# Seven small re-orderings in a four-layer fp32 kernel whose engines all run handwritten instruction lists

## The chip, the cores and the metric

The kernel runs on one core of a Trainium2 chip. The metric is the device time of one execution in microseconds (us), taken as the median over several runs. One core has a matrix engine (TensorE, PE in the profile; its weight loads are PEld), a vector engine (VectorE, DVE), a scalar engine (ScalarE, ACT), a general one (GpSimd, POOL) and SyncE (SP), which here only issues transfers. Each engine runs its own list of instructions in order and waits on semaphores for the others.

## The reference

Two blocks run one after the other on one sequence of 256 tokens of width 1024, all in fp32. Cut to the parts that matter here:

```python
def hybrid_layer(x, c, ...):                      # twice, l = 0, 1
    mod = jax.nn.silu(c) @ ada_w + ada_b          # six modulation vectors of 1024
    sh_m, sc_m, gt_m, sh_f, sc_f, gt_f = split(mod, 6)
    h = rms_norm(x, norm_mix) * (1 + sc_m) + sh_m
    (aq, ak, av, bq, ..., cqkv, cz, ca, cb) = split(h @ w_in)
    o_a = banded_attention(apply_rope(aq), apply_rope(ak), av, A_WINDOW, sinks)
    o_b = nsa_mixer(...)                          # compressed, selected and window branches
    o_c = gated_delta_net(cqkv, ca, cb, cz, ...)  # conv, silu, l2norm of q and k, decays, scan over chunks
    x = x + gt_m * (concat([o_a, o_b, o_c]) @ w_out)
    h = rms_norm(x, norm_ffn) * (1 + sc_f) + sh_f
    gate, up = split(h @ w_gate_up, 2)
    return x + gt_f * ((jax.nn.silu(gate) * up) @ w_down)

def second_block(x, ...):                         # one "even" and one "odd" layer
    for layer in range(2):
        h = rmsnorm(x, attn_norm[layer])
        # even: two attentions with a relative bias (rel_bias through t5_bucket), the
        #       second over the keys that an index score selects; odd: dilated mixture
        x = x + mixed @ w_o[layer]
        h = rmsnorm(x, ffn_norm[layer])
        x = x + conv_ffn(h, w_up[layer], conv_w[layer], conv_b[layer], w_down[layer])
    return rmsnorm(x, final_norm)
```

## The kernel before

**The GEMMs.** Activations lie as channels x tokens in SBUF. Each fp32 GEMM is made of three products of a faster type: weights and activations are each split into a high and a low part, and `three` multiplies w_hi·x_hi, w_hi·x_lo and w_lo·x_hi into one accumulator (L656 to L658). Weights come in chunks of 2 MB (128 x 4096 fp32). SP loads each into one of three slots of `ring` (L535); ACT copies a half of it to `w_hi` (`high`, L1448, 128 x 2048); DVE subtracts and writes `w_lo` (`low`, L1964); PE waits for the `w_lo` of the half before its first product. A half has a running number; `AHEAD` is how many buffers of `w_hi` there are.

**The order.** There is no scheduler. The body of each engine is written out by hand, and for every stage the pieces of small work (rope, attention, norms, softmax) are woven between the halves of the weights. So the order in which calls stand in an engine's function is the order in which it works, and an instruction that waits holds all behind it.

**The places that are touched**, in the order of the program:

- *Input stage* of the hybrid layers (l = 0, 1; about 82 to 125 us in layer 0, the same rows 426 us later in layer 1). ACT evacuates the GEMM's tiles (`rows_of`), applies silu after the convolution (`conv_silu`) and makes the `w_hi` of the next halves. DVE (`input_columns`) makes `w_lo` (`lows`), rope (`rope(l, t)`: L2092 to L2094, cos and sin products of one channel tile and of its rotation) and the l2norm of q and k (`unit_rows`: L2056 to L2061, which needs a square root from ACT, L1565). PE makes the rotations (`rotate`, L843), and from the third tile on each waits for the rope two tiles earlier (`rope_done`), whose bank it overwrites.
- *Mixing stage*. SP's list holds the six ada chunks, the two chunks of `w_out`, and in layer 0 a small vector load and a copy of `bias_dram`, replicated over the partitions, into `bias_wide` in DRAM (L599, 4096 rows of 384 elements, 6 MB written). After it come the chunks of `w_gu`. Here each load of a chunk waits for the slot (`acc_ready`). In the last part of this stage PE runs the delta net's scan over chunks (L952 to L969), and ACT and DVE make the halves of `w_out` between the scan's steps (`late_high`).
- *Down projection* `dn0` of layer 0. PE runs `part_sum(j, part)`: 33 products on one half of 128 x 1408. Between them stand the modulations of layer 1 (`modulations`, L773: four multiplies onto one column each), where `NEXT_ADA` says ahead of which j. The sums that the later of these read are made by POOL (`weigh`, L2652 and L2654), which starts the next vector only once an earlier modulation has been read (`mod_ready`).
- *Even layer*. Attention is done in units u: PE makes scores, DVE `logits(u)` (L1993: bias added and the maximum), ACT `exps(u)` (L1479), PE transposes the result (`transposes`, L800), ACT copies it to `pT` (`copy_pt`, L1490), PE multiplies by the values (`values`, L813). Between the units stand the halves of the input GEMM, and at the end `out_part(b, j, k0, k1, parts)`, pieces of the output GEMM. DVE also picks the largest index scores (`highest`) there.

## Time and profile before

| | us |
|---|---|
| median of 3 runs | 1584.33 |
| lowest and highest | 1584.12, 1587.38 |
| the profiled execution's own time | 1584.12 |
| its span in the trace | 1582.1 |

| engine | busy us | share of the span |
|---|---|---|
| PE | 1491.2 | 94% |
| PEld | 1419.4 | 90% |
| DVE | 1010.9 | 64% |
| ACT | 811.6 | 51% |
| POOL | 294.3 | 19% |

The span is what the trace covers from the first to the last instruction; the profiled execution lasted 2.0 us longer than it. A share of 94% is an average over the whole program. Matmuls are pipelined, so a busy PE is not PE at its peak. Of the chain of waits that ended last, PE holds 80% of the span, DVE 8% and ACT 7%; on PE the three lines of products (L656 to L658) have 23%, 22% and 22%. The page has also the clock that was granted to TensorE, 1.0 being full speed (2.4 GHz) and 0.5 the lower level (1.2 GHz); its mean over the execution was 0.977.

### The profile page before, as it was taken

How to read it: one execution, taken by the hardware profiler on the slowest of the kernel's cores; microseconds unless marked ns; L12 is line 12 of the kernel's file. 1: busy time of each engine (PE TensorE's matmuls, PEld its weight loads, DVE VectorE, ACT ScalarE, POOL GpSimd, SP SyncE). 2: the span in 40 equal slices, each digit the busy share in tenths (PEclk: the TensorE clock that was granted, in tenths of full speed). 3: DMA queues.
4: the chain of work that ended last, by engine and by line, in shares of the span. 5: the costliest groups of instructions: out<-in, count | busy, mean ns of one | idle time of the engine just before them, and what ended most of it. 6: DMA issues, size and time to landing. Idle time of an engine off the chain costs nothing.

```text
span 1582.1 us, 29674 instructions
## 1 busy us (share of the span) xinstructions
PE 1491.2 (94%) x12380; PEld 1419.4 (90%) x12380; DVE 1010.9 (64%) x1342; ACT 811.6 (51%) x1319; POOL 294.3 (19%) x190
## 2 busy tenths in 40 slices
PE   6999988999989999889999998979999999899997
PEld 2997878999889877889999997879999998899997
DVE  1685457876657844576546577657885655677854
ACT  3774365443347544544434455456754456566642
POOL 0002203997900022058000001100000001000000
PEclk8999999999999999999999999989999999999999
DMA  9455665764544365165535542244535543344442
GB/s 387 167 198 214 224 207 213 256 257 182 227 169 180 122 260 213 55 237 189 190 141 192 213 161 107 107 160 160 199 140 183 200 157 140 128 160 165 174 155 92
DMA packets 31925, 287.92 MB, mean 182 GB/s; under 512 B 3079, under 2 KB 11559, under 8 KB 12488
## 3 DMA queue, kind: packets, MB, share of 16 engines
q1 hardware_dynamic: 27400, 267.42, 45.6%
q0 software_dynamic: 2304, 16.78, 2.9%
q10 hardware_dynamic: 2112, 2.15, 0.4%
q8 instruction: 84, 1.38, 0.3%
q14 instruction: 25, 0.20, 0.0%
HBM read 285.23 MB, written 7.39 MB: 185 GB/s over the span
## 4 chain that ended last, share of the span: by engine, by line
PE 80%; DVE 8%; ACT 7%; issue 3%; POOL 1%; DMA 1%; SPq 0%; DVEq 0%; ACTq 0%
PE bank L656 23%; PE bank L657 22%; PE bank L658 22%; DVE w_lo L1964 2%; ACT w_hi L1448 2%; PE bank L969 1%; PE bank L800 1%; PE bank L759 1%; PE bank L952 1%; PE bank L967 1%; PE bank L813 1%; PE bank L773 1%; PE bank L735 1%; PE bank L788 1%; DMA ring<-ada 1%
## 5 line engine op out<-in xcount | busy, mean ns | idle before, releaser
L656 PE MATMUL bank<-hi_T,w_hi 128*128 128x256 f32 x2184 | 630.6, 289 | 30.4 <-DVE h_lo L1949 17.0
L658 PE MATMUL bank<-hi_T,w_lo 128*128 128x256 f32 x2184 | 624.7, 286 | 0.0
L1964 DVE TENSOR_TENSOR w_lo<-ring,w_hi 128x2048 fp32r<-128x2048 f32 (+1 forms) x226 | 508.3, 2256 | 180.5 <-ACT w_hi L1448 178.7
L657 PE MATMUL bank<-h_lo,w_hi 128*128 128x256 f32 x2056 | 588.8, 286 | 0.0
L1448 ACT ACTIVATE w_hi<-ring 128x2048 fp32r<-128x2048 f32 (+1 forms) x226 | 391.7, 1734 | 262.9 <-PE bank L658 242.7
L656 PEld LDWEIGHTS bank<-hi_T,w_hi 128*128 128x128 f32 x2184 | 426.6, 195 | 36.6 <-issue 30.0
L658 PEld LDWEIGHTS bank<-hi_T,w_lo 128*128 128x128 f32 x2184 | 426.3, 195 | 0.0
L657 PEld LDWEIGHTS bank<-h_lo,w_hi 128*128 128x128 f32 x2056 | 402.2, 196 | 0.4 <-issue 0.2
L656 PE MATMUL bank<-act_hi,w_hi 128*128 128x256 f32 x704 | 200.0, 284 | 5.7 <-DVE w_lo L1964 5.7
L657 PE MATMUL bank<-act_lo,w_hi 128*128 128x256 f32 x704 | 199.2, 283 | 0.0
L658 PE MATMUL bank<-act_hi,w_lo 128*128 128x256 f32 x704 | 199.2, 283 | 0.0
L656 PEld LDWEIGHTS bank<-act_hi,w_hi 128*128 128x128 f32 x704 | 135.1, 192 | 6.7 <-DVE w_lo L1964 6.7
L657 PEld LDWEIGHTS bank<-act_lo,w_hi 128*128 128x128 f32 x704 | 135.1, 192 | 0.0
L658 PEld LDWEIGHTS bank<-act_hi,w_lo 128*128 128x128 f32 x704 | 135.1, 192 | 0.0
L2625 POOL TENSOR_TENSOR arena<-arena,rec 128x512 f32<-128x512 f32 (+1 forms) x16 | 25.8, 1611 | 578.2 <-DVE rec L2009 578.2
L2654 POOL TENSOR_TENSOR pT<-pT,arena 128x512 f32<-128x512 f32 x48 | 100.2, 2087 | 3.8
L2589 DVE SCALAR_TENSOR_TENSOR arena<-bank,v,arena 128x254 f32<-128x254 f32 (+1 forms) x176 | 72.8, 476 | 38.7 <-ACT arena L1900 38.5
L2647 POOL TENSOR_TENSOR arena<-arena,c_silu 128x512 f32<-128x512 f32 x64 | 91.7, 1462 | 8.7 <-DMA arena<-ada 8.3
L657 PE MATMUL bank<-mix_lo,w_hi 128*128 128x256 f32 x256 | 72.4, 283 | 0.0
L656 PE MATMUL bank<-w_hi,hi_T 128*128 128x256 f32 (+2 forms) x240 | 69.7, 290 | 0.0
L657 PE MATMUL bank<-w_lo,hi_T 128*128 128x256 f32 (+2 forms) x240 | 68.5, 286 | 0.0
L658 PE MATMUL bank<-w_hi,h_lo 128*128 128x256 f32 (+2 forms) x240 | 68.3, 285 | 0.0
(268 smaller groups left out, 1923.9 us busy)
## 6 DMA issues: line engine op xcount, KB each, us to landing
ring<-w_gu SPq DMA_DIRECT2D x22, 2048.0 KB, 7.8
ring<-w_dn SPq DMA_DIRECT2D x32, 1408.0 KB, 6.1
ring<-w_up SPq DMA_DIRECT2D x22, 2048.0 KB, 7.9
ring<-ada SPq DMA_DIRECT2D x16, 2048.0 KB, 9.0
ring<-w_mix SPq DMA_DIRECT2D x11, 2048.0 KB, 8.2
arena<-ada POOLq DMA_DIRECT2D x16, 1024.0 KB, 6.8
ring<-even_in SPq DMA_DIRECT2D x8, 2048.0 KB, 7.8
ring<-odd_in SPq DMA_DIRECT2D x6, 2048.0 KB, 7.9
```

The costliest lines, as they stand in the source:

```text
L656: nc.tensor.matmul(out, wh, xh, start=start, stop=False)
L657: nc.tensor.matmul(out, wh, xl, start=False, stop=False)
L658: return nc.tensor.matmul(out, wl, xh, start=False, stop=stop)
L735: last = nc.tensor.matmul(bank[:, 7, 0:S], const("ones"), h[:, k, :], start=(k == 0), stop=(k == KT - 1))
L759: last = nc.tensor.matmul(bank[rows, 7, 0:S], c_wide[:, k, :], w[:, k, half * S:half * S + S], start=k < 4, stop=k >= 4, tile_position=(0, ...
L773: last = nc.tensor.matmul(bank[:, 7, at:at + 1], sums_m[:, t * P:t * P + P], ones, start=True, stop=True)
L1448: nc.scalar.activation(w_hi[:, u % AHEAD, 0:size], ring[:, slot, part * size:(part + 1) * size], ACT.Copy)\
L1964: V.tensor_tensor(w_lo[:, n % SLOTS, at], ring[:, n % SLOTS, at], w_hi[:, u % AHEAD, 0:size].bitcast(F32), ALU.subtract).then_inc(w_lo_rea ...
L2589: V.scalar_tensor_tensor(out=cv[:, b, half, shift:S], in0=bank[:, 2 * b + half, 0:S - shift], scalar=cw[:, tap, at], in1=cv[:, b, half, sh ...
L2625: ins = G.tensor_tensor(out, out, along(rec[:, b, :], w), ALU.mult)
L2647: ch.mark(G.tensor_tensor(ada_late[:, k:k + 1, :], ada_late[:, k:k + 1, :], along(c_silu[:, k:k + 1], CH), ALU.mult))
L2654: last = G.tensor_tensor(out, out, ada_late[:, k, :], ALU.add)
```

## The change

Seven places change. No arithmetic, no buffer and no semaphore is added or taken away: calls change places. The lines of the program after the change are one lower in number from the mixing stage's loads on.

1. `NEXT_ADA` and `down`: in `dn0` the modulation 12 stands behind `part_sum(0, 1)` and `part_sum(1, 1)`, and 13 ahead of j = 3. Before, 12 and 13 stood together ahead of these two.
2. SP, layer 0: the vector load, the wait for `tab_out` and the copy to `bias_wide` stand ahead of the loads of `w_out`.
3. PE, even layer: the four channel tiles of `out_part(0, 2, ...)` that stood ahead of `transposes(u0 + 7)` now stand behind it.
4. ACT, input stage of both hybrid layers: `high(u0 + 7 + AHEAD)` stands ahead of `rows_of(l, 1)` and `conv_silu(l, 2)`.
5. ACT, even layer: `exps(u0 + 7)` stands ahead of `copy_pt(u0 + 6)`.
6. DVE, input stage of both hybrid layers: `unit_rows` and half 12's `w_lo` stand ahead of rope 0 and 1, half 13's ahead of rope 2 and 3.
7. DVE, even layer: the first quarter of `highest` and the next `w_lo` stand ahead of `logits(u0)`, the second quarter ahead of `recip(u0)`.

```diff
-    NEXT_ADA = (1, 1, 5, 7)
+    NEXT_ADA = (1, 3, 5, 7)
...
-                load_phase(f"out{l}", w_out[l], 0, full)
                 if l == 0:
                     sp.dma_start(v2[:, :, :], vec2).then_inc(vec2_in, 16)
 
                     sp.wait_ge(tab_out, 16)
                     sp.dma_start(bias_wide, bass.AP(tensor=bias_dram.tensor, offset=0,
                                                     ap=[[BIAS_W, 32], [0, P], [1, BIAS_W]])).then_inc(wide_out, 16)
+                load_phase(f"out{l}", w_out[l], 0, full)
                 load_phase(f"gu{l}", w_gu[l], 4, full)
...
-                        modulations(m, m + NEXT_ADA.count(j))
+                        modulations(m, m + 1)
 
                 pe.wait_ge(hidden_ready, done - 5)
                 part_sum(0, 0)
                 part_sum(1, 0)
-                next_modulation(1)
                 pe.wait_ge(hidden_ready, done)
                 part_sum(0, 1)
                 part_sum(1, 1)
+                next_modulation(1)
...
                 out_part(0, 1, 0, 6, (1,))
-                out_part(0, 2, 0, 4, (0,))
                 transposes(u0 + 7)
-                out_part(0, 2, 4, 6, (0,))
+                out_part(0, 2, 0, 6, (0,))
                 values(u0 + 7)
...
+                high(u0 + 7 + AHEAD)
                 rows_of(l, 1)
                 conv_silu(l, 2)
-                high(u0 + 7 + AHEAD)
...
+                exps(u0 + 7)
                 copy_pt(u0 + 6)
-                exps(u0 + 7)
                 copy_pt(u0 + 7)
...
                 log_decays(l)
+                unit_rows(l)
+                lows(12, 13)
                 rope(l, 0)
                 rope(l, 1)
-                lows(12, 13)
-                unit_rows(l)
+                lows(13, 14)
                 rope(l, 2)
                 rope(l, 3)
-                lows(13, 14)
...
+                highest(0, 0, 4)
+                low(h0 + 10 + AHEAD)
                 dve.wait_ge(bias_in, 16)
                 logits(u0)
-                highest(0, 0, 4)
-                low(h0 + 10 + AHEAD)
+                highest(0, 4, 8)
                 recip(u0)
-                highest(0, 4, 8)
```

DVE in the input stage of layer 0, before. `cn` and `sg` are the tables and the scratch of rope, `gt_copied` says that ACT has laid out q and k as tokens x channels, `g_fun` that ACT's functions are done.

```order
L2092 TENSOR_TENSOR sg<-arena,cn 128x256 [waits rot_ready,gemm_freed]
L2093 TENSOR_TENSOR sg<-bank,cn 128x256
L2094 TENSOR_TENSOR arena<-sg 128x256 [waits dve_chain]
L2092 TENSOR_TENSOR sg<-arena,cn 128x256 [waits rot_ready,gemm_freed,rope_done]
L2093 TENSOR_TENSOR sg<-bank,cn 128x256
L2094 TENSOR_TENSOR arena<-sg 128x256 [waits dve_chain]
L1964 TENSOR_TENSOR w_lo<-ring,w_hi 128x2048 [waits w_hi_ready,rope_done]
L2056 RECIPROCAL small<-small 128x16 [waits g_fun]
L2057 TENSOR_SCALAR small<-small 128x8 [waits dve_chain]
L2059 TENSOR_TENSOR arena<-pT,small 128x1024 [waits gt_copied,dve_chain]
L2060 TENSOR_TENSOR arena<-pT,small 128x1024
L2061 TENSOR_TENSOR arena<-arena,small 128x1024 [waits dve_chain]
```

The same place after the change:

```order
L2055 RECIPROCAL small<-small 128x16 [waits g_fun]
L2056 TENSOR_SCALAR small<-small 128x8 [waits dve_chain]
L2058 TENSOR_TENSOR arena<-pT,small 128x1024 [waits gt_copied,dve_chain]
L2059 TENSOR_TENSOR arena<-pT,small 128x1024
L2060 TENSOR_TENSOR arena<-arena,small 128x1024 [waits dve_chain]
L1963 TENSOR_TENSOR w_lo<-ring,w_hi 128x2048 [waits w_hi_ready]
L2091 TENSOR_TENSOR sg<-arena,cn 128x256 [waits rot_ready,gemm_freed]
L2092 TENSOR_TENSOR sg<-bank,cn 128x256
L2093 TENSOR_TENSOR arena<-sg 128x256 [waits dve_chain]
L2091 TENSOR_TENSOR sg<-arena,cn 128x256 [waits rot_ready,gemm_freed,rope_done]
L2092 TENSOR_TENSOR sg<-bank,cn 128x256
L2093 TENSOR_TENSOR arena<-sg 128x256 [waits dve_chain]
```

Rope of tiles 0 and 1 has moved behind the five instructions of `unit_rows` and the `w_lo` of half 12.

SP in the mixing stage of layer 0, before (a row is one chunk, or several in a row; `acc_ready` frees the ring's slot):

```order
L535 DMA ring<-ada 128x4096 [waits acc_ready] x3
L535 DMA ring<-w_out 128x4096 [waits acc_ready] x2
L596 DMA v<-vec 128x384
L599 DMA bias_wide<-bias_dram 4096x1x384 [waits tab_out]
L535 DMA ring<-w_gu 128x4096 [waits acc_ready]
```

And after:

```order
L535 DMA ring<-ada 128x4096 [waits acc_ready] x3
L595 DMA v<-vec 128x384
L598 DMA bias_wide<-bias_dram 4096x1x384 [waits tab_out]
L535 DMA ring<-w_out 128x4096 [waits acc_ready] x2
L535 DMA ring<-w_gu 128x4096 [waits acc_ready]
```

The copy to `bias_wide` has moved ahead of both loads of `w_out`, which lie in the same queue.

ACT at the end of the even layer's attention, before, from `exps(u0 + 6)` on (`mix_hi_woven` is the high part of the attention's output):

```order
L1479 ACTIVATE arena,sums<-arena,negm 128x128 x3
L1740 ACTIVATE mix_hi_woven<-mix 128x512 [waits o_evac]
L1490 ACTIVATE pT<-bank 128x512 [waits pv_done,trans_ready]
L1479 ACTIVATE arena,sums<-arena,negm 128x256 [waits logits_done]
L1479 ACTIVATE arena,sums<-arena,negm 128x256 x3
L1490 ACTIVATE pT<-bank 128x512 [waits pv_done,trans_ready]
```

And after:

```order
L1478 ACTIVATE arena,sums<-arena,negm 128x128 x3
L1739 ACTIVATE mix_hi_woven<-mix 128x512 [waits o_evac]
L1478 ACTIVATE arena,sums<-arena,negm 128x256 [waits logits_done]
L1478 ACTIVATE arena,sums<-arena,negm 128x256 x3
L1489 ACTIVATE pT<-bank 128x512 [waits pv_done,trans_ready] x2
```

The copy to `pT` of unit 6 now stands behind the four exponentials of unit 7.

## Rows read from the trace of the kernel before

**Rows 1.** Timeline, PE, start of layer 1; in brackets the idle time before.

```profile
464.20 0.55 PE L656 MATMUL bank<-hi_T,w_hi 128*128 128x256 f32 x1 [4.22 <-DVE h_lo L1949]
```

**Rows 2.** Timeline, PE, even layer: its longest idle time among the units.

```profile
967.53 0.38 PE L788 MATMUL bank<-arena 64*128 64x128 f32 x2 [3.31 <-ACT arena L1473]
```

**Rows 3.** Windows: length, busy us (x instructions) of PE, PEld, DVE, ACT, POOL; PEclk.

```profile
464.00:470.00 6.00, 5.80 (x28) 5.83 (x29) 6.00 (x14) 2.75 (x6) 0.00 (x0) 0.53 0.01 3
966.00:972.00 6.00, 4.47 (x31) 3.95 (x32) 4.06 (x7) 3.26 (x6) 2.25 (x1) 0.72 0.01 3
```

**Rows 4.** Timeline, ACT and DVE, input stage of layer 0: start, length, engine, instruction.

```profile
100.50 0.31 ACT L1565 ACTIVATE small<-small,cn 128x16 f32<-128x16 f32 x1
103.26 2.29 DVE L1964 TENSOR_TENSOR w_lo<-ring,w_hi 128x2048 fp32r<-128x2048 f32 x1 [0.49 <-ACT w_hi L1448]
105.47 0.25 DVE L2056 RECIPROCAL small<-small 128x16 f32<-128x16 f32 x1
109.50 0.42 DVE L2092 TENSOR_TENSOR sg<-arena,cn 128x256 f32<-128x256 f32 x1
111.99 2.29 DVE L1964 TENSOR_TENSOR w_lo<-ring,w_hi 128x2048 fp32r<-128x2048 f32 x1
```

**Rows 5.** Timeline, PE, same stage.

```profile
104.51 1.02 PE L843 MATMUL bank<-arena,cn 128*128 128x256 f32 x4
```

**Rows 6.** Timeline, SP's queue, mixing stage of layer 0.

```profile
179.67 10.39 SPq L535 DMA_DIRECT2D ring<-w_out  x2
190.58 0.62 SPq L599 DMA_DIRECT2D bias_wide<-bias_dram  x1
200.32 9.84 SPq L535 DMA_DIRECT2D ring<-w_gu  x1
```

**Rows 7.** Tile ring, SP's queue, window 200 to 201: the one w_gu transfer.

```profile
DMA to landing us min/median/max: 27.6/27.6/27.6
```

**Rows 8.** Timeline, ACT and PE, last level of the mixing stage, layer 0.

```profile
202.15 1.90 ACT L1448 ACTIVATE w_hi<-ring 128x2048 fp32r<-128x2048 f32 x1
206.06 0.49 PE L969 MATMUL bank<-arena 128*128 128x128 f32 x3
```

**Rows 9.** Timeline, ACT and PE, last units of the even layer.

```profile
1025.24 0.60 ACT L1490 ACTIVATE pT<-bank 128x512 f32<-128x512 f32 x1 [0.90 <-PE bank L800]
1030.71 0.19 ACT L1479 ACTIVATION_READ_ACCUMULATOR arena<-arena,negm 128x1 f32 x1
1027.48 0.33 PE L813 MATMUL bank<-pT,arena 128*64 128x128 f32 x2
1028.83 0.39 PE L656 MATMUL bank<-mix_hi_woven,w_hi 128*128 128x256 f32 x1 [0.70 <-DVE negm L1996]
1033.13 1.10 PE L800 MATMUL bank<-cn,arena 128*128 128x128 f32 x8 [0.44 <-POOL arena L2625]
1035.40 1.09 PE L813 MATMUL bank<-pT,arena 128*64 128x128 f32 x16 [0.46 <-ACT pT L1490]
```

**Rows 10.** Timeline, DVE, first units of the even layer.

```profile
949.61 0.75 DVE L1993 SCALAR_TENSOR_TENSOR arena<-bank,small,arena 128x512 f32<-128x512 f32 x1
954.19 2.29 DVE L1964 TENSOR_TENSOR w_lo<-ring,w_hi 128x2048 fp32r<-128x2048 f32 x1
959.59 2.29 DVE L1964 TENSOR_TENSOR w_lo<-ring,w_hi 128x2048 fp32r<-128x2048 f32 x1
```

**Rows 11.** Timeline, PE, POOL and DVE, down projection of layer 0.

```profile
404.63 0.39 PE L656 MATMUL bank<-act_hi,w_hi 128*128 128x256 f32 x1 [1.75 <-DVE w_lo L1964]
447.57 0.28 PE L773 MATMUL bank<-cn,pT 128*128 128x1 f32 x2
394.12 1.27 POOL L2652 TENSOR_TENSOR pT<-arena 128x512 f32<-128x512 f32 x1 [6.70 <-PE bank L773]
430.81 7.94 POOL L2654 TENSOR_TENSOR pT<-pT,arena 128x512 f32<-128x512 f32 x4
400.44 4.14 DVE L1964 TENSOR_TENSOR w_lo<-ring,w_hi 128x1408 fp32r<-128x1408 f32 x1 [0.99 <-ACT w_hi L1448]
```

## The prediction, made before the changed kernel ran

> **What bounds the kernel now.** I read the page first. PE is busy for 94% of the span and holds 80% of the chain that ended last, DVE 8% and ACT 7%. So PE's own list sets the time, and another engine counts only where PE stands idle for it. Reordering adds no work to PE; each edit is worth the idle time that it opens or closes on PE. The second view was PE's timeline, for the idle time in brackets and what ended it. The largest are the norms' (4.22 us at the start of layer 1, [rows 1]) and 3.31 us among the units of the even layer [rows 2]. The third was the windows behind such idle times. Behind the 4.22 us the granted clock was 0.53 over 6 us, where PE ended 28 products; behind the 3.31 us it was 0.72 over 6 us [rows 3]. Thus an idle time of over 3 us costs a second time: 6 x (1 - 0.53) = 2.8 us in the first place, 6 x (1 - 0.72) = 1.7 us in the second. Then I followed, for each edit, the timeline of the engine on which it lies to the next thing that PE waits for.
>
> **Input stage, both layers (DVE's rope behind `unit_rows`, ACT's `high` moved up): 2 x +4.1 us.** In layer 0 ACT ends the square root that `unit_rows` needs at 100.50 + 0.31 = 100.8 [rows 4]. Before, DVE made rope 0 and 1 and half 12's `w_lo` while it waited for that. Now `unit_rows` stands first, so DVE idles up to 100.8, then needs for it 109.50 - 105.47 = 4.0 us (its start to the next rope): 104.9. The `w_lo` takes 105.47 - 103.26 = 2.2: 107.1. A pair of ropes takes 111.99 - 109.50 = 2.5, so rope 0 is done at about 108.35 and rope 1 at 109.6. PE rotates tiles 2 and 3 in the group at 104.51 [rows 5]; the one for tile 3, in its second half, started at about 104.8 and now waits for rope 1, to 109.6. That is +4.8. Behind it, small waits of half a us, like the 0.49 in brackets in [rows 4], partly vanish, since DVE has done part of its work early; I give back 0.7, an estimate. Moving one `w_hi` (it takes less than its `w_lo`, 2.2) ahead of two evacuations delays PE by at most that much, earlier in the same stage, and the wait that follows swallows it: nothing. Bounds for each layer: 0 (all hidden) and +7.0 (4.8 + 2.2). I take +4.1, as each step has its row and PE's list has only the rotation next.
>
> **SP's copy to `bias_wide` ahead of `w_out`: +3.9.** SP issued the two loads of `w_out` from 179.67 on, over 10.4 us, and the copy at 190.58 [rows 6]. The `w_gu` chunk was issued at 200.32, 9.7 us behind the copy, and landed 27.6 us after its issue [rows 7], with SP held 9.84 us in issuing it. The copy writes 6 MB in pieces of 1.5 KB, and what comes behind it in the queue waits. Now the copy goes out at the level ahead of `w_out`, at about 179.67 - 10 = 169.7 to 170.5, and `w_out` 0 is issued 9.2 us behind it, about as `w_gu` was before. So it lands at 179.67 + 27.6 = 207.3. Before, ACT made its `w_hi` at 202.15; now at 207.3 to 209.2. PE's scan step at 206.06 stood 2.0 us behind the end of that `w_hi` [rows 8], but its own evacuations are only part of the 2.0; it starts between 209.2 and 211.2, and I take 210.0: +3.9. Bounds: 0 if the load passes the copy, +6 if the copy takes longer beside the ada loads than it took there. Layer 1 has no such copy.
>
> The Trainium skill, page "DMA: Bandwidth & Descriptors", section "Queues, rings and completion order", says that each DMA engine consumes a queue's descriptors in ring order, but that data descriptors carry no barrier, so that a later one may finish first. The 27.6 us agrees with the first half. By the second half alone this term would be 0, and it is one of the rivals below.
>
> **End of the even layer (`exps(u0 + 7)` ahead of `copy_pt(u0 + 6)`, `transposes` moved up): +2.4.** ACT's exponentials of unit 7 end at 1030.71 + 0.19 = 1030.9. The copy of unit 6 (0.60) now comes behind them: 1031.5. On PE `values(u0 + 6)` waits for that copy; it started at 1027.48 and will start at 1031.5, +4.0. Between it and `values(u0 + 7)` at 1035.40 stood three waits, 0.70, 0.44 and 0.46 [rows 9]; all three end before PE now gets there (the third since a whole channel tile now covers the copy of unit 7). 4.0 - 1.6 = +2.4. Bounds 0 and +4.0.
>
> **First units of the even layer (`highest` ahead of `logits(u0)`): +1.0.** DVE's `logits(u0)` goes back from 949.61 by a quarter of `highest` and one `w_lo`, 3.2 + 2.2 = 5.4, to 955.0: between 949.61 and the `w_lo` at 954.19 stood the logits, 1.4 (0.75 and a second pass over the same width), and that quarter [rows 10]. Unit 0 itself is wanted late by PE, but ACT's exponentials and evacuations move behind, and with them the next `w_hi`. I follow it to the `w_lo` at 959.59, which then starts at about 960.6. PE's scores at 967.53 come 1.0 later, while the 3.31 us idle ahead of them splits up [rows 2]. Bounds 0 and +5.4; I take the lower part since the same two DVE pieces come out again behind.
>
> **Down projection, the modulations: -0.6.** PE had an idle time of 1.75 at 404.63, waiting for a `w_lo` that took 4.14 us beside POOL's multiplies, which began at 394.12, when both modulations had been read. The same subtraction of a full half, 1.45 times as wide, takes 2.29 [rows 4] (the 1.75, the 4.14 and POOL's start: [rows 11]). With modulation 12 behind 66 products, of 6 x 0.53 / 28 = 0.114 us each at full clock [rows 3], say 0.12, POOL begins 8 us later and this `w_lo` is free of it. But POOL's chain has a due time: its last adds end at 430.81 + 7.94 = 438.75, now 446.8, and PE reads them for modulation 15, at 447.57 before. So PE can gain only to about 447.0: -0.6. Bounds: -3.9 (the 1.75 and, as an estimate, 2.1 for a second wait of the same kind, if POOL catches up) and +4 (if POOL and DVE hold each other at new places and PE waits for POOL).
>
> **Sum.** 8.2 + 3.9 + 2.4 + 1.0 - 0.6 = +14.9.
>
> **The clock: +6.6.** New idle times of some 4 us are four: one in each input stage (4.1), at the scan (3.9) and at `values(u0 + 6)` (4.0), all above the 3.31 behind which the clock fell. Each then costs 1.7 to 2.8, middle 2.2. I count three: in one input stage the two short waits may already lie in a slow stretch, and few products follow there. 3 x 2.2 = 6.6, in all +21.5. The profiled execution took 1584.12, so 1605.6; the median stands 0.2 above it, which I leave out.
>
> **The rivals.**
> - *The waits come but the clock stays*: 1584.1 + 14.9 = 1599.0. For it: PE has single small matmuls inside these waits. Against: [rows 1 to 3].
> - *The load passes the copy*: no 3.9, and no 2.2 of clock behind it: 1599.5. For it: 16 engines share the transfer. Against: 27.6 us [rows 7].
> - *Half of the delays are hidden* by slack that I have not seen, at about half the sum and no clock: 1584.1 + 7.5 = 1591.6. Against: the waits were followed one by one to PE.
> - *More than the forecast*: PE waits for POOL at modulation 15 (+4), and all four idle times slow the clock (+2.2): 1611.8.
> - *Faster*: in `dn0`, DVE and POOL no longer hold each other, worth 3.9, and the other edits cost nothing: 1584.1 - 3.9 = 1580.2. It decides the sign only if the other terms together stay under 3.9, which is less than one of the two input stages. For it: 4.14 against 2.29 [rows 4, 11]. Against: POOL's chain ends as late as PE needs it.
> - *No change*: 1584.3, if each wait falls into slack.
>
> **How the numbers follow.** Forecast 53%, with its own range 1600 to 1611; clock stays 15%; load passes 8%; half hidden 9%; more 6%; faster 5%; no change 4%. A difference under 0.2% (3 us) can't be told from none. Faster 0.05, same 0.04, slower 0.91. For the range of 8 in 10 I leave out the two ends and the lower part of the half-hidden case: 1593 to 1611.
>
> **What would show it.** In the changed profile: DVE idle to about 100.8 in the input stage and PE idle some 4.5 us ahead of a rotation, in both layers; the `w_out` transfer at 27 us from issue to landing and PE idle 4 us ahead of L968; PE idle 4 us ahead of L812 for unit 6; modulation 15 within 1 us of where it was relative to the start of `dn0`; and PEclk under 0.75 behind three or more of these. I am wrong if PE's idle time in the input stage stays under 2 us, if `w_out` lands within 20 us, or if `dn0` alone moves by more than 3 us.

## The result and the profile after

The changed kernel takes 1609.06 us in the median of 4 runs (1606.56 to 1612.13), against 1584.38 for the kernel before beside it: a ratio of 1.0156, with a 95% interval of 1.0142 to 1.0170. It is 24.7 us slower. The forecast was 1605.6 with a range of 1593 to 1611.

The page of the changed kernel, its first lines and its chain that ended last:

```profile
span 1608.1 us, 29671 instructions
PE 1499.7 (93%) x12380; PEld 1428.8 (89%) x12380; DVE 1008.6 (63%) x1342; ACT 811.0 (50%) x1319; POOL 293.6 (18%) x190
PE 76%; DVE 7%; ACT 6%; POOL 4%; DMA 3%; issue 3%; SPq 0%; DVEq 0%; ACTq 0%; POOLq 0%
```

PE's share of the chain fell from 80% to 76%; POOL, which had 1%, has 4%, and DMA went from 1% to 3%. So two of the new waits are seen in the chain: one for POOL, one for a transfer. PE's busy time rose by 8.5 us (1491.2 to 1499.7) for the same 12380 matmuls, and the mean granted clock of the execution went from 0.977 to 0.969.

Where the 26.0 us of span went is read from PE's timeline, one execution of each kernel, cut at the start of idle times that both kernels have (the norms', and those ahead of the scan's end):

| stretch, its end in before and after | before, us | after, us | more |
|---|---|---|---|
| start, to 33.55 / 33.35 | 33.55 | 33.35 | -0.2 |
| layer 0, input stage and scan, to 203.67 / 208.78 | 170.1 | 175.4 | +5.3 |
| end of its mixing stage, to 249.55 / 260.38 | 45.9 | 51.6 | +5.7 |
| gate and up GEMM, to 387.86 / 399.64 | 138.3 | 139.3 | +1.0 |
| `dn0`, to 459.98 / 477.19 | 72.1 | 77.6 | +5.4 |
| layer 1, input stage and scan, to 629.76 / 652.33 | 169.8 | 175.1 | +5.4 |
| end of its mixing stage, to 675.63 / 698.21 | 45.9 | 45.9 | 0.0 |
| to the last units of the even layer, 1010.75 / 1033.38 | 335.1 | 335.2 | +0.1 |
| end of the even layer's attention and output, to 1054.63 / 1081.12 | 43.9 | 47.7 | +3.9 |
| the rest, to 1582.1 / 1608.1 | 527.5 | 527.0 | -0.5 |

Not all of the 5.3 us in layer 0 is the change's. The idle time of the first norm, at the start of that stretch, was 5.25 us in this execution and 4.44 in the one of before; it lies ahead of every edit, and kernels below that change nothing ahead of it have 5.25 there too. That is 0.8 us; 4.5 are left.

The input stage of layer 0 in the changed kernel, timeline of DVE and PE (start, length, instruction, in brackets the idle time ahead and what ended it):

```profile
101.75 0.25 DVE L2055 RECIPROCAL small<-small 128x16 f32<-128x16 f32 x1 [0.46 <-ACT small L1564]
105.78 2.28 DVE L1963 TENSOR_TENSOR w_lo<-ring,w_hi 128x2048 fp32r<-128x2048 f32 x1
107.98 0.42 DVE L2091 TENSOR_TENSOR sg<-arena,cn 128x256 f32<-128x256 f32 x1
...
92.61 0.47 PE L827 MATMUL bank<-cn,arena 128*128 128x128 f32 x1 [2.88 <-ACT arena L1646]
109.34 0.67 PE L843 MATMUL bank<-arena,cn 128*128 128x256 f32 x2 [1.71 <-DVE arena L2093]
110.59 0.67 PE L843 MATMUL bank<-arena,cn 128*128 128x256 f32 x2 [0.58 <-DVE arena L2093]
```

Against [rows 4] the order is the one forecast: `unit_rows` waits for the square root and takes 4.03 (101.75 to 105.78), the `w_lo` takes 2.2 (to 107.98), then rope. All of it is 0.9 late. The waits in this stage did not cause that: ACT was already 0.9 late at the table load ahead of the first moved call (83.56, and 82.63 before), and layer 0's first product had started 0.6 late. At 92.61 PE's idle time, for ACT's silu, had grown from 1.09 to 2.88. PE's wait for rope is then only 1.71 + 0.58, not 4.8, because PE itself came 3 us later.

In layer 1 the silu's wait was 2.88 again, and the wait for rope 3.27:

```profile
534.20 0.33 PE L827 MATMUL bank<-cn,arena 128*128 128x128 f32 x1 [2.88 <-ACT arena L1646]
550.93 0.76 PE L843 MATMUL bank<-arena,cn 128*128 128x256 f32 x1 [3.27 <-DVE arena L2093]
```

Timeline of SP's queue at the copy, then of ACT and PE behind it:

```profile
176.09 0.72 SPq L598 DMA_DIRECT2D bias_wide<-bias_dram  x1
184.78 11.08 SPq L535 DMA_DIRECT2D ring<-w_out  x2
...
212.54 1.91 ACT L1447 ACTIVATE w_hi<-ring 128x2048 fp32r<-128x2048 f32 x1 [5.18 <-DMA ring<-w_out]
...
214.99 0.58 PE L969 MATMUL bank<-arena 128*128 128x128 f32 x1 [3.66 <-ACT arena L1605]
```

The tile `ring` in SP's queue, window 184.7 to 184.9, which holds the first of the two loads:

```profile
DMA to landing us min/median/max: 27.7/27.7/27.7
```

27.7 us from issue to landing is what w_gu had in [rows 7] (27.6). ACT stands 5.18 for it, PE 3.66.

`dn0`, timeline of POOL and PE in the changed kernel:

```profile
413.81 2.28 POOL L2651 TENSOR_TENSOR pT<-arena 128x512 f32<-128x512 f32 x1 [14.62 <-PE bank L773]
453.31 8.58 POOL L2653 TENSOR_TENSOR pT<-pT,arena 128x512 f32<-128x512 f32 x4
...
461.95 0.37 PE L773 MATMUL bank<-cn,pT 128*128 128x1 f32 x1 [6.50 <-POOL pT L2653]
```

This wait of 6.50 us, for the sums of modulation 15, is the largest that the change made. In [rows 11] PE came to it at 447.57 without waiting. In return PE's two waits for `w_lo` in this stage, 1.75 at 404.63 [rows 11] and 2.11 at 418.87 in the timeline of before, are gone: 2.6 us more of idle time in all, and 2.8 of the 5.4 are left for the clock. PE's second wait in the kernel before, and DVE's first `w_lo` beside POOL's chain in the changed kernel:

```profile
418.87 0.39 PE L656 MATMUL bank<-act_hi,w_hi 128*128 128x256 f32 x1 [2.11 <-DVE w_lo L1964]
```

```profile
413.32 1.61 DVE L1963 TENSOR_TENSOR w_lo<-ring,w_hi 128x1408 fp32r<-128x1408 f32 x1
```

The windows of the changed kernel behind six of its longer idle times (length, busy us and instructions of PE, PEld, DVE, ACT, POOL, then the granted clock):

```profile
92.60:96.00 3.40, 3.39 (x16) 3.39 (x17) 0.20 (x1) 3.38 (x4) 0.00 (x0) 0.50 0.00 0
215.00:218.00 3.00, 3.00 (x14) 3.00 (x15) 2.46 (x2) 3.00 (x10) 0.00 (x0) 0.50 1.01 431
462.00:468.00 6.00, 6.00 (x28) 6.00 (x29) 0.34 (x2) 0.00 (x0) 0.00 (x0) 0.50 0.02 8
1054.00:1058.00 4.00, 3.95 (x25) 3.78 (x26) 0.42 (x1) 0.00 (x0) 1.70 (x1) 0.64 0.00 0
534.20:537.60 3.40, 3.40 (x29) 3.40 (x30) 0.18 (x1) 3.38 (x4) 0.00 (x0) 1.00 0.00 0
550.90:556.90 6.00, 5.91 (x22) 5.07 (x23) 5.67 (x10) 0.00 (x0) 0.00 (x0) 0.51 0.01 3
```

TensorE stood at its lower level (1.2 GHz) behind the 2.88 us of layer 0, the 3.66 and the 6.50, and for most or part of the window behind 3.27 and 3.88. Behind the same 2.88 us in layer 1 it kept its full clock (29 products in 3.40 us, 16 in layer 0), and fell behind the wait for rope instead. So each input stage has one fall, behind one wait or the other.

### The profile page after: what moved, and what is told of

The parts are those of the page before. It is cut to its first block, busy times and chain, and to the rows that moved or that the text cites. A ratio compares the mean times of both kernels' runs of the same rounds, so it can differ in the third digit from the quotient of the medians.

```text
span 1608.1 us, 29671 instructions
## 1 busy us (share of the span) xinstructions
PE 1499.7 (93%) x12380; PEld 1428.8 (89%) x12380; DVE 1008.6 (63%) x1342; ACT 811.0 (50%) x1319; POOL 293.6 (18%) x190
## 4 chain that ended last, share of the span: by engine, by line
PE 76%; DVE 7%; ACT 6%; POOL 4%; DMA 3%; issue 3%; SPq 0%; DVEq 0%; ACTq 0%; POOLq 0%
PE bank L656 22%; PE bank L657 21%; PE bank L658 21%; ACT w_hi L1447 2%; DMA ring<-w_out 2%; DVE w_lo L1963 2%; POOL pT L2653 2%; PE bank L969 1%; DMA ring<-ada 1%; PE bank L800 1%; PE bank L759 1%; PE bank L813 1%; POOL arena L2646 1%; PE bank L967 1%; PE bank L952 1%
## 5 line engine op out<-in xcount | busy, mean ns | idle before, releaser
L2646 POOL TENSOR_TENSOR arena<-arena,c_silu 128x512 f32<-128x512 f32 x64 | 85.7, 1367 | 9.1 <-DMA arena<-ada 8.7
```

Source lines behind the costliest of these rows:

```text
L2646: ch.mark(G.tensor_tensor(ada_late[:, k:k + 1, :], ada_late[:, k:k + 1, :], along(c_silu[:, k:k + 1], CH), ALU.mult))
```

## The experiments

The times of one kernel spread by a few us: 25 runs of the kernel before gave 1584.19 to 1591.35. Below, "beside it" is the median of the runs of before made on the same chip at the same time. The ratio is not made of the two medians, and may lie 1 to 2 us off their difference; where that matters, both are said.

### DVE's input stage alone

```diff
                 log_decays(l)
+                unit_rows(l)
+                lows(12, 13)
                 rope(l, 0)
                 rope(l, 1)
-                lows(12, 13)
-                unit_rows(l)
+                lows(13, 14)
                 rope(l, 2)
                 rope(l, 3)
-                lows(13, 14)
```

> The kernel before, with only DVE's input stage changed in both hybrid layers (unit_rows and half 12's w_lo ahead of rope 0 and 1). Theory: PE waits for rope before the third rotation, as priced in the prediction, +4.1 in each layer, and since no earlier wait has made PE late, the idle time there is 4.5 to 5 us and the clock falls behind it: +4.1 + 2.2 in each layer, 1596 to 1598. Rival 1: the wait comes but the clock stays: 1592 to 1593. Rival 2: the 10.4 us that the changed kernel lost in its two input stages need ACT's edit too; then this one alone costs under 3 us: 1587 or less.

Measured: 1598.75 (4 runs, 1598.02 to 1598.83), 12.8 above the 1585.99 beside it; ratio 1.0068 (1.0042 to 1.0093). This one edit holds about half of the whole loss (10.8 us by the ratio). Its timeline, PE:

```profile
108.26 0.67 PE L843 MATMUL bank<-arena,cn 128*128 128x256 f32 x2 [3.77 <-DVE arena L2094]
109.51 0.77 PE L843 MATMUL bank<-arena,cn 128*128 128x256 f32 x1 [0.58 <-DVE arena L2094]
```

The rotation that the prediction had at 108.35, with rope 1 at 109.6, starts at 108.26, and the next at 109.51. The steps of the working hold to 0.1 us. The two waits make 4.35 in layer 0, 0.40 of which was there before; in layer 1 the first is 3.77 too, and the slower rotations cover the second. In this execution the stretch of input stage and scan took 176.5 us in layer 0 and 175.1 in layer 1, against 170.1 and 169.8: 6.4 and 5.3 more. In layer 0, 0.8 of it is again the first norm's idle time (5.25), so 1.6 and 1.9 are left for the clock behind the waits. The execution has another 3.2 us at places that the edit does not touch, the ends of the two mixing stages; the last section comes back to it. Rival 2 (under 3 us) is out. Rival 1 (the clock stays, +6 to +7) touches the low end of the interval (+6.7), but not the windows: the 4 us from 108 on have a granted clock of 0.63, those from 542 on 0.57.

### ACT's input stage alone, and both

```diff
+                high(u0 + 7 + AHEAD)
                 rows_of(l, 1)
                 conv_silu(l, 2)
-                high(u0 + 7 + AHEAD)
```

> The kernel before, with only ACT's input stage changed in both hybrid layers (the w_hi ahead of rows_of(l, 1) and conv_silu(l, 2)). The prediction gave it nothing. Theory: PE's wait for the silu grows from 1.09 to 2.9 us, as in the changed kernel, the later wait of 1.07 goes, and the clock falls to the lower level for 3.4 us behind it (0.50 granted there), which costs 1.7: 0.7 + 1.7 in each layer, together +4.8, 1588 to 1590. Rival: 2.9 us are too little to cost clock by themselves, and the fall was tied to what both edits did together: +1.4, 1585.5 to 1586.5.

Measured: 1590.91 (10 runs), 4.9 above what stood beside it; ratio 1.0026 (1.0015 to 1.0037). The prediction had nothing here. The view of PE's timeline shows the wait:

```profile
92.08 0.33 PE L827 MATMUL bank<-cn,arena 128*128 128x128 f32 x1 [2.88 <-ACT arena L1647]
```

2.88 instead of 1.09 + 1.07 is only 0.7 more idle time in each layer. The clock fell behind it in both layers (granted 0.67 and 0.55 over the 3.4 us from 92.1 and from 520.3 on). But the trace shows only about 1.3 us more in each input stage and scan, first norm left out, so 0.6 for the clock where the theory had 1.7. Another 1.6 us lie at the end of layer 1's mixing stage; that the edit caused those is not shown. Then both edits of the stage:

> The kernel before, with DVE's and ACT's input stage both changed in both hybrid layers. Alone they cost 12.8 (DVE's) and 4.9 (ACT's), 17.7 if they add up. Theory: they overlap, since what ACT's edit makes PE late (2.88 of idle time and the slow clock behind it) is taken from PE's wait for rope, as the changed kernel's trace has it (1.7 to 3.3 there instead of 3.77): +10 to +11. Rival: they add, +17 to +18, and the overlap in the changed kernel came from other edits.

Measured: 1597.49 (4 runs, 1594.53 to 1599.99), 11.6 above the 1585.86 beside it; ratio 1.0069 (1.0046 to 1.0092). They overlap, as the theory had it, though with 11.6 against 10 to 11. Both together cost no more than DVE's alone (12.8; the intervals of the ratios overlap). In layer 0 PE waits 2.89 and then 3.28 instead of 3.77; in layer 1 it waits 2.89 and then only 0.54 and 0.58. The windows behind the 2.89 and behind the wait for rope, layer 0 and then layer 1:

```profile
91.80:95.20 3.40, 3.36 (x29) 3.36 (x30) 0.23 (x1) 3.38 (x4) 0.00 (x0) 1.00 0.00 0
108.60:112.60 4.00, 3.94 (x13) 3.06 (x14) 3.93 (x6) 0.00 (x0) 0.00 (x0) 0.50 0.00 0
524.80:528.20 3.40, 3.40 (x16) 3.40 (x17) 0.17 (x1) 3.38 (x4) 0.00 (x0) 0.50 0.00 0
541.50:545.50 4.00, 3.39 (x23) 2.99 (x24) 3.29 (x4) 1.71 (x1) 0.00 (x0) 1.00 0.02 4
```

Again one fall in each layer: where the clock falls behind the first wait, PE comes so late to the rope that the second is short and costs none.

### The copy to `bias_wide`

The copy ahead of the loads, alone (edit 2 of the change):

> The kernel before, with only SP's copy to bias_wide moved ahead of the loads of w_out in layer 0. Theory: w_out 0 lands 27 to 28 us after its issue, PE idles 3.7 us for it in the scan and loses clock behind that: +5.7 as in the changed kernel between the scan and the end of the mixing stage, 1589.5 to 1590.5. Rival: the move of earlier stages by some us put the copy beside other transfers; alone it lands sooner and costs the 3.9 of the prediction without clock, 1588, or nothing, 1584.

Measured: 1591.19 (10 runs), 5.2 above what stood beside it; ratio 1.0029 (1.0017 to 1.0040). The landing took 27.3 us, so the rival that it lands sooner is out. PE waited 2.50 for it, not the 3.7 of the theory: in this execution the clock had fallen already behind an old idle time of 1.48 at 205.88 (granted 0.52 over the 6 us from there, 1.00 before), so PE came later. Wait and clock together are as forecast, their split is not.

Then the same copy at the same time from another queue:

```diff
                     exps(u0 + lv + 1)
+                    if l == 0 and lv == 2:
+                        act.dma_start(bias_wide, bass.AP(tensor=bias_dram.tensor, offset=0,
+                                                         ap=[[BIAS_W, 32], [0, P], [1, BIAS_W]])).then_inc(wide_out, 16)
                     if lv >= 5:
```

> The kernel before, with the copy to bias_wide issued on ACT's DMA queue behind the exponentials of level 2 of the scan (about 171 us in the trace of before), thus at the time at which the changed kernel issues it from SP, and no longer in the queue of the w_out loads. Theory (order in the queue holds the load): w_out 0 lands within 10 to 15 us of its issue, in time for its w_hi at 202, and the kernel is within 1 us of before. Rival (the copy holds the DMA engines whoever issued it): w_out 0 lands after 25 us or more and the kernel loses the same 5 us as bias_first.

Measured: 1586.42 (10 runs) against 1586.54; ratio 1.0002 (0.9989 to 1.0015). The tile `ring` in SP's queue, window 180 to 200:

```profile
L535 SPq DMA_DIRECT2D ring<-w_out x2: 327/328/328, 180.5 to 190.6; - x2
DMA to landing us min/median/max: 11.0/12.8/14.6
```

Issued at 170.0, the copy now took 46.4 us to land, and the two loads of `w_out` 11.0 and 14.6 instead of 27: they overtook it. Each slowed the other: without a copy beside them the loads took 7.8 and 8.6 in the kernel before, and the copy took 32.5 there. But what held the load for 27 us was standing behind the copy in the same queue. The Trainium skill, page "DMA: Bandwidth & Descriptors", section "Queues, rings and completion order", says that descriptors are consumed in ring order on each engine, and that SP and ACT have rings of their own. Both halves agree with the 27.3 and the 11.0 to 14.6.

### The modulations of `dn0`

Edit 1 of the change, alone:

> The kernel before, with only the modulations 12 and 13 of the down projection moved back. The prediction had -0.6 here, the changed kernel lost 5.4 us in that stage: PE waited 6.5 us for POOL ahead of modulation 14 or 15. Theory: POOL restarts 8 us later and its chain is no shorter (48 us against 44.6), because DVE's w_lo now falls on its adds; PE waits about 6 us and then runs 4 us or so at the lower clock: +5 to +6, 1589 to 1590.5. Rival: the 48 us come from where DVE's pieces happened to lie after the earlier delays; alone POOL needs 44.6 and the wait is under 3 us: 1584 to 1586.

Measured: 1592.83 (10 runs), 6.8 above what stood beside it; ratio 1.0037 (1.0025 to 1.0049), somewhat more than forecast. PE waits 6.50 here as in the changed kernel, and POOL's chain takes 48.1 us (405.04 to 453.11) here too, so its length does not come from the delays of earlier stages, which was the rival. Then the same kernel with products that nothing uses in PE's wait:

```diff
+            def keep_busy(calls, at=5):
+                for _ in range(calls):
+                    nc.tensor.matmul(bank[:, at, 0:S], const("rot"), const("cos"), start=True, stop=True)
...
                         if m == ADA_L:
                             pe.wait_ge(mod_read, 2)
+                        if j == 7:
+                            keep_busy(11, 0)
                         modulations(m, m + 1)
```

> mod_late with eleven products of fp32 constants (some 5.6 us of PE, into an unused bank) in the idle time of 6.5 us ahead of the last modulation of the down projection. They compute nothing that is used. mod_late is 6.8 slower than before; this run splits that into the wait and the clock. Theory: the wait for POOL stays, the clock behind it stays at 1.00, and it is 2 to 4 us faster than mod_late: +3 to +5 against before. Rival: the products delay nothing and give nothing back, since the slow stretch behind the wait has another cause: +6.8.

Measured: 1590.16 (10 runs), 4.3 above the 1585.86 beside it; ratio 1.0022 (1.0012 to 1.0032). The 6 us behind the wait, first in the kernel with the wait alone, then with the products:

```profile
453.00:459.00 6.00, 5.83 (x27) 5.83 (x28) 0.34 (x2) 0.00 (x0) 0.11 (x1) 0.50 0.04 16
```

```profile
452.40:458.40 6.00, 6.00 (x51) 6.00 (x51) 0.34 (x2) 0.88 (x1) 0.00 (x0) 1.00 0.03 14
```

Same work, same wait for POOL, 27 matmuls against 51. So of the 6.8 us about 2.5 are clock and 4.3 are the wait, less the waits that went (by the ratios 5.9, 2.4 and 3.5). The two kernels were not run beside each other; each is taken against its own runs of before, and their intervals overlap, so the clock's share rests on the windows more than on the times.

The third run moved the two modulations the other way:

```diff
+                next_modulation(1)
                 part_sum(0, 0)
                 part_sum(1, 0)
-                next_modulation(1)
```

> The kernel before, with the modulations 12 and 13 of the down projection moved the other way, ahead of its first part_sum (0, 0). PE idles 1.1 us there anyway, waiting for a w_lo, and POOL idles 6.7 us until they are read, so POOL restarts some 4 us earlier. Theory: DVE and POOL then hold each other at other places; the idle times of 1.75 and 2.11 on PE shrink by a part, -1 to -2: 1583 to 1585 beside a before of 1585 to 1586. Rival: the stand-off only moves, and PE waits for other w_lo as long: no change.

Measured: 1593.75 (5 runs), 7.9 above the 1585.86 beside it; ratio 1.0046 (1.0032 to 1.0060). Both theory and rival were wrong. PE and DVE of this kernel:

```profile
392.50 0.34 PE L773 MATMUL bank<-cn,pT 128*128 128x1 f32 x1 [5.79 <-DVE act_lo L1983]
...
388.21 3.51 DVE L1964 TENSOR_TENSOR w_lo<-ring,w_hi 128x1408 fp32r<-128x1408 f32 x1 [0.95 <-ACT w_hi L1448]
391.64 0.68 DVE L1983 TENSOR_TENSOR act_lo<-arena,act_hi 128x512 fp32r<-128x512 f32 x1
392.24 0.15 DVE L2348 TENSOR_TENSOR mod<-bank,v 128x8 f32<-128x8 f32 x1
```

The modulation waits for `mod_read`, that is for DVE to have read the older ones from the same bank (L2348). DVE reads them behind a `w_lo` and `act_lo`, at 392.24. The theory had followed POOL's side of the handshake and not this one. Earlier is as bad as later here, for another wait.

### The even layer

Edits 3 and 5, the end of the attention:

> The kernel before, with only the end of the even layer changed (exps(u0 + 7) ahead of copy_pt(u0 + 6) on ACT, the whole channel tile behind transposes(u0 + 7) on PE). Theory: PE waits 3.9 us ahead of values(u0 + 6), three waits of together 1.6 go, and the clock behind it costs something over 1: +3.5 as in the changed kernel's trace, 3 to 4 slower than the runs of before beside it. Rival: no clock is lost, +2.3.

Measured: 1590.36 (5 runs), 3.8 above the 1586.54 beside it; ratio 1.0033 (1.0019 to 1.0047). PE's timeline has the wait of the working ([rows 9]: 1031.5 against 1027.48, +4.0):

```profile
1033.75 0.33 PE L813 MATMUL bank<-pT,arena 128*64 128x128 f32 x2 [3.88 <-ACT pT L1489]
```

With 1.6 of old waits gone that leaves 2.3, and 1.5 of the 3.8 for the clock, within the theory. The interval of the ratio begins at +3.0 us (0.0019 x 1586), so the rival at +2.3 is out.

Edit 7, the first units:

> The kernel before, with only DVE's first units of the even layer changed (a quarter of highest and a w_lo ahead of logits(u0)). Theory: nothing. In the changed kernel the stage's idle times moved (3.31 ahead of scores became 1.16 there and 3.27 ahead of the transposes) and their sum with the clock behind stayed the same: within 0.5 us of the runs of before. Rival, the prediction's step: +1.0 as units are handed on later, seen as a shift of PE behind unit 2 by 1 us.

Measured: 1586.68 (10 runs) against 1586.54; ratio 1.0006 (0.9996 to 1.0017). No change that can be measured. PE of this kernel:

```profile
962.12 0.54 PE L800 MATMUL bank<-cn,arena 128*128 128x128 f32 x2 [3.27 <-POOL arena L2625]
```

The idle time of 3.31 ahead of the scores [rows 2] has become one of 3.27 ahead of the transposes before them, and 1.40 that stood there one of 1.17 ahead of other scores. The wait was taken earlier, not added.

### The clock, by itself, in the kernel before

```diff
                 norm_sums(n + 1)
+                keep_busy()          # six products of constants, bank 5
                 up(f"gu{l}", norm_end[n + 1] - KT, m + 7)
...
                     norm_sums(n)
+                    keep_busy()
...
                 norm_sums(n + 1)
+                keep_busy()
                 up(f"up{l}", norm_end[n + 1] - KT)
```

> The kernel before, with six products of fp32 constants (128 x 128 by 256 columns, into an unused bank; about 3.1 us of PE) behind the sums of five norms, where PE idles 4.1 to 4.2 us. They compute nothing that is used; every other result is as before. Theory: the idle time itself is what lowers the clock behind it, at 1.7 to 2.8 us for each of these norms; with PE kept busy the granted clock stays at 1.00 and the kernel is 8 to 12 us faster than before: ratio 0.993 to 0.995. Rival: the clock falls for another reason (what PE starts with behind the norm, or the load of the norm itself), and nothing is gained; or PE's start behind the norm is held up by the extra products, and it is 1 to 2 us slower.

Measured: 1575.75 (4 runs, 1574.98 to 1576.47), 10.8 below the 1586.54 beside it; ratio 0.9939 (0.9922 to 0.9956). The window at the start of layer 1, to be held against the first row of [rows 3], and PE's first product there:

```profile
464.00:470.00 6.00, 5.22 (x41) 5.16 (x42) 6.00 (x15) 3.35 (x7) 0.00 (x0) 1.00 0.01 3
...
464.78 0.35 PE L656 MATMUL bank<-hi_T,w_hi 128*128 128x256 f32 x1 [1.63 <-DVE h_lo L1957]
```

41 matmuls instead of 28 in the same 6 us, clock 1.00 instead of 0.53. Nothing but PE's idle time was changed: from 4.22 to 1.63 behind the extra products. That is 10.8 / 5 = 2.2 us for each idle time (1.9 by the ratio), the price that the prediction took from the middle of two windows.

> norm_busy with seven of the unused products at each of the five norms instead of six, and five more (2.6 us) in the even layer ahead of the scores of unit 2, where PE idles 3.31 us and then runs 6 us at a mean granted clock of 0.72. Theory: that place too keeps its clock and gives back 1.3 to 1.7 us more than norm_busy: 11 to 13 us faster than before, ratio 0.992 to 0.993. Rival: PE is held up there by the units' waits and not by its clock, or the seventh product makes PE late behind a norm: no faster than norm_busy (0.9939).

Measured: 1574.33 (5 runs, 1572.52 to 1577.63), 12.1 below the 1586.46 beside it; ratio 0.9926 (0.9913 to 0.9940). The even layer, same work as in the second row of [rows 3]:

```profile
962.00:968.00 6.00, 4.46 (x42) 3.75 (x41) 4.06 (x7) 3.25 (x6) 2.25 (x1) 1.00 0.00 0
```

42 matmuls at 1.00 instead of 31 at 0.72. This version beats both kernels. Whether it beats the version with six products at five norms is not shown: the intervals overlap.

## Why the prediction was right, and where a step failed

The sign, the time (1609.06 for 1605.6) and the main mechanism were right: each edit was followed to the next wait of PE, and the new idle times cost clock as well. But some of its own signs went the other way. It called itself wrong if `dn0` alone moved by more than 3 us, and `dn0` moved by 5.4; and modulation 15 was to stay within 1 us of its place behind the start of `dn0`, and came 2.6 later. PE's wait for rope, forecast at some 4.5 in both layers, was 1.7 with 0.6 and 3.3. That the total still fell into the range is in part luck. In the traces the change is +26.1 for the forecast +21.5. The modulations are 6.0 off, and 1.0 in the gate and up GEMM was not forecast; the other terms came out 2.4 us lower together than forecast and hid a part of it. The single steps:

- **DVE's input stage.** Right to 0.1 us in its chain; +4.1 a layer before clock, where alone 3.95 more idle time came in layer 0 and 3.4 in layer 1. Right too that it is the largest term: 12.8 of the 24.7 alone (10.8 by the ratio).
- **ACT's input stage.** The step by which the wait that follows swallows it, and it costs nothing, failed. Alone it costs 4.9. The idle time grew by 0.7 a layer only, but behind the one wait of 2.88 the clock fell, where behind the two of 1.09 and 1.07 it had not, and I had priced clock only for idle times above 3.31. Of the 4.9 the trace shows 2.6 in the two stages; where the rest comes from is open. Together with DVE's edit it adds nothing (11.6 for both), since a fall behind the 2.88 takes the place of the one behind the wait for rope; there the step came out right for another reason than the one given.
- **The copy.** Right: landing 27.7 for the forecast 27.6, PE's wait 3.66 for 3.9, +5.7 with clock for 3.9 + 2.2. Alone the split was another, 2.50 of wait and the rest clock. The rival in which the load passes the copy needs another queue, as the run on ACT's queue shows.
- **End of the even layer.** Right: wait 3.88 for 4.0, together +3.9 in the changed kernel and 3.8 alone, for 2.4 + 2.2.
- **First units.** Mis-sized: +1.0 forecast, nothing measured. I followed DVE's queue to the `w_lo` and the scores, and not PE's wait ahead of the transposes, which took the delay first.
- **The modulations.** This is the step that failed. Wrong, in sign: -0.6 forecast, +5.4 in the changed kernel, +6.8 alone. The restart of POOL 8 us later came as forecast (14.62 of idle time instead of 6.70). What failed is "its last adds end at 438.75, now 446.8": it took POOL's chain as equally long. In the changed kernel it runs from 413.81 to 461.89, 48.1 us, against 44.6 from 394.12 to 438.75. Its first three additions take 6.3 us where they took 4.0, which is 2.3 of the 3.5 us; the first alone takes 2.28 for 1.27 [rows 11]. Before, DVE had no `w_lo` beside them; now one runs at 413.32 to 414.93 and one at 416.37 to 418.95. (What starts at 394.12 is the first addition too, L2652, and not a multiply as the prediction says; the multiplications beside the slow `w_lo` start at 399.06.) So the gain on DVE's side (its `w_lo` at 410.43 takes 1.63 where the one at 400.44 took 4.14) was paid for by POOL, which was now the later of the two. The restart alone, 7.9 us later, would have fitted into the 8.8 us by which POOL was ahead of PE (438.75 to 447.57); with 3.5 us more of chain modulation 15 comes 2.6 later. The other 2.8 us of the 5.4 are clock, a term that the prediction put at nothing here without a reason: if PE gains up to 3.9 at the `w_lo` and only 0.6 in all, it has to wait some 3.3 ahead of modulation 15. The rival "more than the forecast" had this wait at +4, and it was right in its mechanism.
- **The clock.** Its price was about right (1.6 to 2.8 where the stretches show it, for 2.2), the count too small: three falls were counted and five came, one in each input stage instead of one in one of them, and one behind the wait for POOL.

The edits alone sum to 11.6 + 5.2 + 6.8 + 3.8 + 0.1 = 27.5 against 24.7 together. The 24.7 is 2.8 short of this sum; runs of before have medians from 1584.4 to 1586.5, so part of this can be spread. In the traces the stretches in which the edits lie are close to additive: 10.3 + 6.3 + 6.5 + 3.5 = 26.7 for the kernels with single edits (first norm left out), and 25.9 in the changed kernel.

## What to carry to other kernels

In a kernel whose bound engine is busy for 94% of the time, a re-ordering is worth the idle time that it opens there plus what the clock takes behind it, and behind a wait of 3 to 4 us that second part was about half as large as the first. A wait that cannot be removed can be filled: a handful of unused matmuls in five waits of 4.1 to 4.2 us made this kernel 0.6% faster. And when a producer is moved, look at both sides of each handshake (who fills the buffer, who empties it), and don't take the length of a chain as fixed when it slides along another engine's work.

## What the runs showed of the hardware

- From the first norm on, idle times of 3.2 us and more on PE, in all fourteen traces, were each followed by a mean granted clock of 0.50 to 0.76 over the next 6 us; behind the 3.57 and 3.81 in the first 11 us of the kernel before it was 1.00. Behind the idle times of 2.88 or 2.89 the clock fell in four of six places and stayed at 1.00 in two. The norms' waits filled down to 1.5 or 1.6 us were followed by 1.00. But an idle time of 1.5 us can be followed by a fall too. The 6 us behind PE's wait of 1.48 at the end of layer 0's mixing stage, first in the kernel before, then in the one with only the modulations moved back, whose edit comes some 180 us later:

```profile
205.10:211.10 6.00, 5.94 (x51) 5.33 (x52) 3.78 (x5) 4.84 (x11) 1.31 (x1) 1.00 1.02 302
205.50:211.50 6.00, 5.96 (x37) 5.11 (x38) 3.77 (x5) 4.84 (x11) 0.69 (x1) 0.72 0.99 301
```

  The end of the mixing stage takes 1.6 us longer with such a fall. The kernel with DVE's edit alone has it in both layers, the one with ACT's in layer 1. Such falls that come and go may be what spreads the times of one kernel by up to 7 us; that was not tested.
- One DVE subtraction on 128 x 1408 took 1.61 to 1.63 us alone, and 4.14 beside POOL's multiplications. These were not drawn out: the four took 4.03 us, 1.0 each, as without DVE's work. The subtraction, begun at 400.44, ended at 404.58, 1.5 us behind the last of them (403.09); that is about the length of its own work. The other way round, a subtraction begun at 413.32 in the changed kernel kept its 1.61 us, and the POOL addition begun at 413.81 took 2.28 instead of 1.27. So the engine that was at work went on at full speed, and the other stood. The Trainium skill, page "SBUF — State Buffer", section "Who interferes with whom", says that a DVE instruction with two inputs in SBUF contends with a GpSimd instruction that reads SBUF, and calls what they share an exclusive lock. Both agree with these numbers. They show besides that DVE did not get its turn between the multiplications of one row, but only behind the last.
- 6 MB copied from DRAM to DRAM in pieces of 1.5 KB held a 2 MB load behind it in its queue to 27 us from issue, and one in another queue to 11 to 15 us; with no copy beside it the load took 8 to 9.
